# A transformer stack on one core: solves in halves, group norm by tokens, another order at the end of the recurrence core, and low weight parts ahead of the next unit's waits

### What does this kernel compute?

```python
def rwkv7_time_mix(x, ...):                      # (1, 512, 1024), 16 heads of 64
    r, k, v = xr @ w_rkv[0], xk @ w_rkv[1], xv @ w_rkv[2]
    g = jax.nn.sigmoid(xg @ g1) @ g2
    ...
    def step(S, inp):                            # one 64x64 state for each head
        sa = jnp.einsum('bhij,bhj->bhi', S, -kk_t)
        S = S * w_t[:, :, None, :] + sa[..., None] * b_t[:, :, None, :] + v_t[..., None] * k_t[:, :, None, :]
        return S, jnp.einsum('bhij,bhj->bhi', S, r_t)
    _, y = lax.scan(step, S0, xs)                # over 512 tokens
    mean = jnp.mean(y, axis=-1, keepdims=True)   # the group norm, over the 64 of a head
    var = jnp.mean(jnp.square(y - mean), axis=-1, keepdims=True)
    y = ((y - mean) * lax.rsqrt(var + GN_EPS)).reshape(B, T, C) * gn_g + gn_b
    bonus = jnp.sum(r_h * k_h * r_k, axis=-1, keepdims=True) * v_h
    return ((y + bonus.reshape(B, T, C)) * g) @ w_o
...
def reference(...):
    # first_block, two layers: half a gated feed-forward, then the time mix (layer 0) or
    # windowed attention with sinks (layer 1), then half a gated feed-forward, norms around each
    x = first_block(...)
    # second_block: two kinds of attention side by side, gated branches, final norm
    return second_block(x, ...)
```

### What was edited?

The split of a unit now computes the low part of unit n-1 before it waits for the load and the free slot of unit n, except where a unit is folded first; the high part is made in two pieces, the first 32 columns by a product with ones. The tables of the mixing stage (segments, gather tables) are made by GpSimd between four parts of the loop over the first feed-forward units. Each solve is a stage of its own for each half u, and the first half stands between the two "first" products. The group norm sums its squares by tokens, 128 tokens x 2 heads at a time, takes root and reciprocal on 128x16, copies the result out over 64 columns a head and turns it back with products by the identity. At the end of the core the order is rearranged: the gates come tile by tile between the links, the gating follows them one by one, ScalarE squares in stages of its own, and the low parts of the first gated tiles, still made by GpSimd behind their high parts, are no longer a stage. New helpers of the labels (which engine has which steps) are left out below.

```diff
@@ -200,11 +201,11 @@
         def split_unit(pool, n, i=None, fold=None):
 
 
-            if n < n_units:
+            def loaded():
                 pool.wait_ge(w_loaded[n % RS], count(16 * (n // RS + 1), i, 16 * RW // RS))
-                if n >= RW:
-                    pool.wait_ge(w_used, count(n - RW + 1, i, RW))
+
             if fold:
+                loaded()
                 fold(pool, w_raw[:, n % RS, :])
             if n:
                 pool.wait_ge(w_hi_ready, count(n, i, RW))
@@ -213,7 +214,12 @@
             if fold:
                 fold(pool, None)
             if n < n_units:
-                pool.tensor_scalar(w_hi[:, n % RW, :], w_raw[:, n % RS, :], 1.0, 0.0, ALU.mult, ALU.add).then_inc(w_hi_ready, 1)
+                if not fold:
+                    loaded()
+                if n >= RW:
+                    pool.wait_ge(w_used, count(n - RW + 1, i, RW))
+                pool.tensor_tensor(w_hi[:, n % RW, 0:HEAD], w_raw[:, n % RS, 0:HEAD], ones[:, 0:HEAD], ALU.mult)
+                pool.tensor_scalar(w_hi[:, n % RW, HEAD:], w_raw[:, n % RS, HEAD:], 1.0, 0.0, ALU.mult, ALU.add).then_inc(w_hi_ready, 1)
 
         def tile_products(pe, outs, ms, hi, lo, first, last, n, i=None, per=0, tell=None):
...
@@ -1274,16 +1281,21 @@
 
                 def fill(l, n):
                     bonus = [("bonus", k) for k, at in enumerate(BONUS_AT) if m == 0 and at == (l, n)]
-                    return bonus + [(name, m + back, *more) for name, back, *more in FILL[l, n] if exists(back)]
-
-                yield from [("first", m, p) for p in (1, 0)] * exists(0) + [("solve", m - 1)] * exists(-1)
+                    late = m == QUADS - 1 and (l, n) == (5, 3)
+                    return bonus + [(name, m + back, *more) for name, back, *more in FILL[l, n] if exists(back) and not late]
+
+                for u in two:
+                    yield from [("first", m, 1 - u)] * exists(0) + [("solve", m - 1, u)] * exists(-1)
                 if m == QUADS:
                     last, ahead = m - 1, m - 2
-                    yield from [("gq", last, 0), ("gq", last, 1), ("go", last, 0), ("go", last, 1), ("g_mean", ahead), ("link", last, 0), ("link", last, 1), ("link", last, 2),
-                                ("link", last, 3), ("g_vt", last), ("link", last, 4), ("g_var", ahead), ("link", last, 5), ("gates", 0), ("link", last, 6),
-                                ("g_rec", ahead), ("gated", 0), ("y", last, 0), ("y", last, 1), ("low", 0), ("g_rstd", ahead), ("g_bonus", last),
-                                ("gates", 1), ("gated", 1), ("g_mean", last), ("low", 1), ("out", 0), ("out", 1), ("out", 2), ("g_var", last),
-                                ("g_rec", last), ("out", 3), ("out", 4), ("g_rstd", last), ("gated", 2), ("low", 2), ("out", 5), ("out", 6), ("out", 7)]
+                    yield from [("gq", last, 0), ("gq", last, 1), ("y", ahead, 1), ("go", last, 0), ("go", last, 1), ("g_mean", ahead, 0),
+                                ("link", last, 0), ("g_mean", ahead, 1), ("g_sq", ahead, 0), ("link", last, 1), ("g_vt", last, 0), ("g_sq", ahead, 1),
+                                ("link", last, 2), ("g_vt", last, 1), ("link", last, 3), ("gate", 0), ("link", last, 4), ("g_var", ahead), ("gate", 1), ("gated", 0, 0),
+                                ("link", last, 5), ("gate", 2), ("g_rec", ahead), ("gated", 0, 1), ("high", 0, 0),
+                                ("link", last, 6), ("gate", 3), ("gated", 0, 2), ("gated", 0, 3), ("high", 0, 1), ("high", 0, 2), ("high", 0, 3),
+                                ("y", last, 0), ("g_bonus", last, 0), ("g_bonus", last, 1), ("y", last, 1), ("g_rstd", ahead), ("gates", 1), ("out", 0),
+                                ("gated", 1), ("g_mean", last), ("low", 1), ("out", 1), ("out", 2), ("g_var", last), ("g_rec", last), ("out", 3), ("g_rstd", last),
+                                ("out", 4), ("gated", 2), ("low", 2), ("out", 5), ("out", 6), ("out", 7)]
                     return
                 for l in LEVELS:
...
@@ -1441,17 +1471,17 @@
                             done = pe.matmul(x_bank[1 - p][r, chunk(n)], z_mat[r, u, n, :], invs[p][r, u, n, :], start=True, stop=True)
                     done.then_inc(*cp.tell(*st))
                 elif name == "solve":
-                    pe.wait_ge(*ca("x", m, 5, 1, 1))
+                    u = st[2]
+                    pe.wait_ge(*ca("x", m, 5, u, 1))
                     pe.wait_ge(*cv("mak_v", m, 0, 1))
-                    for u in two:
-                        for n in range(8):
-                            done = pe.matmul((one, other)[u][n // 4][:, n % 4 * P:(n % 4 + 1) * P], turned[:, u, n, :], mixed_a[:, u, n, :],
-                                             start=True, stop=True)
+                    for n in range(8):
+                        done = pe.matmul((one, other)[u][n // 4][:, n % 4 * P:(n % 4 + 1) * P], turned[:, u, n, :], mixed_a[:, u, n, :],
+                                         start=True, stop=True)
                     done.then_inc(*cp.tell(*st))
                 elif name == "gq":
                     u = st[2]
-                    pe.wait_ge(*cv("solve", m, u))
-                    pe.wait_ge(*ca("solve", m, u))
+                    pe.wait_ge(*cv("solve", m, u, 0))
+                    pe.wait_ge(*ca("solve", m, u, 0))
                     tokens((one, other)[u], u, [(lambda p, j, q: solved[half(p), u, slot(j, q), CH:], beside)]).then_inc(*cp.tell(*st))
                 elif name == "go":
...
                 elif name == "g_bonus":
                     banks = x_bank if m == QUADS - 1 else one
-                    pe.wait_ge(*(cv("g_rstd", m - 1, 1) if m == QUADS - 1 else cv("mrb", m + 1, 1)))
-                    for u in two:
+                    for u in st[2:] or two:
+                        if m < QUADS - 1:
+                            pe.wait_ge(*cv("mrb", m + 1, 1))
+                        else:
+                            pe.wait_ge(*(ca("g_vt", m, 1) if u else ca("g_var", m - 1, 0)))
                         done = pe.matmul(banks[u][:], spread[0:HEADS, 2 * m + u, :], head_a[0:HEADS, :], start=True, stop=True)
...
@@ -1559,29 +1592,35 @@
                     if m < QUADS - 2:
                         pe.wait_ge(*ca("a_tok", m + 2, 1))
                     elif m == QUADS - 2:
-                        pe.wait_ge(*ca("g_vt", QUADS - 1, 1))
+                        pe.wait_ge(*ca("g_vt", QUADS - 1, 0))
                     for u in two:
-                        done = pe.matmul(sums[0:HEADS, :], gather[:, 2 * m + u, 0:HEADS], r_arr[:, 2 * m + u, :], start=u == 0, stop=u == 1)
+                        k = 2 * m + u
+                        for t in range(TT):
+                            done = pe.matmul(of_tokens(sums, u, t), r_arr[:, k, t * P:(t + 1) * P], gather[:, k, 2 * k:2 * k + 2], start=True, stop=True)
                     done.then_inc(*cp.tell(*st))
                 elif name == "g_rstd":
                     banks = group_banks(m, x_bank, one)
-                    pe.wait_ge(*cv("g_rec", m, 0))
+                    pe.wait_ge(*cv("g_rec", m, 1))
                     if m < QUADS - 2:
                         pe.wait_ge(*ca("b_tok", m + 2, 1))
+                    elif m == QUADS - 2:
+                        pe.wait_ge(*cv("g_bonus", QUADS - 1, 1))
                     for u in two:
-                        done = pe.matmul(banks[u][:], spread[0:HEADS, 2 * m + u, :], s_arr[0:HEADS, 2 * m + 1, :], start=True, stop=True)
+                        for t in range(TT):
+                            done = pe.matmul(banks[u][:, t * P:(t + 1) * P], flat(s_arr[:, 2 * m:2 * m + 2, :])[:, (TT * u + t) * P:(TT * u + t + 1) * P], ident[:],
+                                             start=True, stop=True)
                     done.then_inc(*cp.tell(*st))
+                elif name == "gate":
+                    pe.wait_ge(*ca("go", QUADS - 1, m // 2, 3))
+                    done = tile_products(pe, [o[:] for o in bank[SETB]], (m,), tg_hi[:], tg_lo[:], True, True, s.n_g)
+                    done.then_inc(*((w_used, 1) if m == 3 else cp.tell(*st)))
                 elif name == "gates":
-                    if m == 0:
-                        pe.wait_ge(*ca("go", QUADS - 1, 0, 3))
-                        pe.wait_ge(*ca("go", QUADS - 1, 1, 3))
-                    else:
-                        pe.wait_ge(*cv("gated", 0, 3))
+                    pe.wait_ge(*cv("gated", 0, 3))
                     unit_products(pe, [o[:] for o in bank[SETB]], tg_hi[:], tg_lo[:], True, True, s.n_g + m)
...
 
         SEGMENTS = (1, 4, 5, 5) * 2
-        rg = Steps("rwkv_pool", [("omu", 0), ("omu", 1)] + [("segment", j) for j in range(8)] + [("fold", k) for k in each] + [("gather", k) for k in each])
-
-        def lora_pool(pool, s):
+        rg = Steps("rwkv_pool", [("omu", 0), ("omu", 1)] + [("segment", j) for j in range(8)] + [("gather", k) for k in each] + [("fold", k) for k in each])
+
```

(84 more changed lines are left out.)

19 lines of the change are left out of this document (12 added, 7 removed).

### Where does the old version spend its time?

One profiled execution on the slowest core, in us unless ns is written; L12 is line 12 of the kernel. 1 busy time (PEld: TensorE's weight loads), 2 busy tenths in 40 slices (PEclk: granted clock), 3 DMA queues, 4 the chain that ended last, 5 costly groups with the idle time before them and its releaser, 6 DMA issues.

```text
span 2788.8 us, 47900 instructions
## 1 busy us (share of the span) xinstructions
PE 2663.7 (96%) x17900; PEld 2163.5 (78%) x17900; DVE 1129.7 (41%) x1659; ACT 637.2 (23%) x1220; POOL 1773.3 (64%) x1795
## 2 busy tenths in 40 slices
PE   8999998988987999999999999999999999999998
PEld 6888876767775788888888888778888878777777
DVE  3333047874554533320633311776333234122354
ACT  2111025423432211100311101443111111354211
POOL 6777676773321577776677776676777757645565
PEclk9999999989998999999999999999999999999998
DMA  4333322210000233333233333432333323322212
GB/s 139 95 95 97 94 72 80 76 54 4 4 4 15 73 88 94 98 95 95 76 95 97 94 95 88 154 122 69 98 97 95 95 76 97 88 61 68 82 46 80
DMA packets 116792, 225.94 MB, mean 81 GB/s; under 512 B 13088, under 2 KB 13856, under 8 KB 115616
## 3 DMA queue, kind: packets, MB, share of 16 engines
q1 hardware_dynamic: 114624, 209.46, 26.5%
q10 hardware_dynamic: 2016, 14.22, 1.4%
HBM read 221.53 MB, written 2.10 MB: 80 GB/s over the span
## 4 chain that ended last, share of the span: by engine, by line
PE 85%; DVE 8%; issue 3%; ACT 2%; POOL 2%; DMA 0%; SPq 0%; POOLq 0%; DVEq 0%; ACTq 0%
PE bank L224 21%; PE bank L226 21%; PE bank L225 21%; DVE h L749 1%; PE bank L1423 1%; PE bank L347 1%; PE bank L1954 1%; PE bank L261 1%; PE bank L262 1%; PE bank L265 1%; DVE x_lo L1177 1%; PE bank L1438 1%; PE bank L2388 1%; PE bank L2571 1%; DVE x_lo L647 1%
## 5 line engine op out<-in xcount | busy, mean ns | idle before, releaser
L211 POOL TENSOR_TENSOR w_lo<-w_raw,w_hi 128x512 fp32r<-128x512 f32 x778 | 1048.3, 1347 | 752.9 <-PE bank L226 588.9
L224 PE MATMUL bank<-x_hi,w_hi 128*128 128x512 f32 x1848 | 728.6, 394 | 3.1 <-DVE x_lo L1811 2.1
L226 PE MATMUL bank<-x_hi,w_lo 128*128 128x512 f32 x1848 | 727.9, 394 | 0.0
L225 PE MATMUL bank<-x_lo,w_hi 128*128 128x512 f32 x1848 | 723.1, 391 | 0.0
L216 POOL TENSOR_SCALAR w_hi<-w_raw 128x512 fp32r<-128x512 f32 x778 | 579.1, 744 | 5.1 <-DMA w_raw<-weights 5.1
L224 PEld LDWEIGHTS bank<-x_hi,w_hi 128*128 128x128 f32 x1848 | 348.3, 188 | 82.5 <-issue 3.4
L225 PEld LDWEIGHTS bank<-x_lo,w_hi 128*128 128x128 f32 x1848 | 347.8, 188 | 77.5 <-issue 0.2
L226 PEld LDWEIGHTS bank<-x_hi,w_lo 128*128 128x128 f32 x1848 | 348.3, 188 | 75.3
L705 DVE TENSOR_TENSOR f<-bank,rstd 128x512 f32<-128x512 f32 x88 | 56.7, 686 | 595.3 <-PE bank L226 587.6
L226 PE MATMUL bank<-mid_hi,w_lo 128*128 128x512 f32 x656 | 257.9, 393 | 0.0
L224 PE MATMUL bank<-mid_hi,w_hi 128*128 128x512 f32 x656 | 256.7, 391 | 0.0
(11 more groups left out here) (470 smaller groups left out, 3710.5 us busy)
## 6 DMA issues: line engine op xcount, KB each, us to landing
w_raw<-weights SPq DMA_DIRECT2D x778, 256.0 KB, 2.6
ada_w<-ada_in ACTq DMA_DIRECT2D x8, 1536.0 KB, 6.9
h<-xT SPq DMA_DIRECT2D x4, 512.0 KB, 7.0
out<-f SPq DMA_DIRECT2D x8, 256.0 KB, 2.2
mask_b<-mask_b_in ACTq DMA_DIRECT2D x1, 640.0 KB, 4.5
spread<-spread_in SPq DMA_DIRECT2D x1, 512.0 KB, 8.0
window<-window_in ACTq DMA_DIRECT2D x1, 512.0 KB, 3.9
masks<-masks_in SPq DMA_DIRECT2D x1, 320.0 KB, 7.7
```

Source lines behind the costliest of these rows:

```text
L211: pool.tensor_tensor(w_lo[:, (n - 1) % RW, :], w_raw[:, (n - 1) % RS, :], w_hi[:, (n - 1) % RW, :].bitcast(F32), ALU.subtract).then_inc(w_ ...
L224: pe.matmul(outs[m], w_hi[:, s, c], hi, start=first, stop=False)
L225: pe.matmul(outs[m], w_hi[:, s, c], lo, start=False, stop=False)
L226: done = pe.matmul(outs[m], w_lo[:, s, c], hi, start=False, stop=last)
```

### How long did it take before?

| what | value |
|---|---|
| time, median of 3 | 2783.91 us (2780.73 to 2784.9) |
| the profiled execution | 2790.69 us, its span 2788.8 us |
| TensorE (PE) busy | 2663.7 us, 96% |
| GpSimd (POOL) busy | 1773.3 us, 64% |
| VectorE (DVE) busy | 1129.7 us, 41% |
| ScalarE (ACT) busy | 637.2 us, 23% |
| chain that ended last | PE 85%, DVE 8%, issue 3%, ACT 2%, POOL 2% |
| granted TensorE clock, mean | 0.98 of full speed |

### What was expected?

Where the change acts, TensorE was taken as the bound and its waits as the price; 2 + 6 + 4 + 9 + 1 = 22 us, taken as 20, gave 2764 us, range 2752 to 2775.

### What happened to the run time?

Faster: a run takes 1.1% less time than it did.

| | before | after |
|---|---|---|
| time, median of 4 | 2784.4 us (2780.73 to 2786.23) | 2757.77 us (2748.4 to 2760.02) |
| ratio after to before, 95% interval | | 0.989 [0.9872, 0.9908] |
| profiled execution | 2790.69 us, span 2788.8 | 2758.67 us, span 2756.6 |
| PE / DVE / POOL busy | 2663.7 / 1129.7 / 1773.3 us | 2652.5 / 1062.2 / 1972.6 us |

A forecast was written before the change was run, and what follows sets the result against it.

The forecast's parts named there:

- the sum of 22 us: Whole kernel: start 2, mixing stage 6, recurrence loop 4, core's end 9, halved solve 1; taken as 20 us.
- The term for the end of the core: End of recurrence core: reordered gating and second y, shorter group-norm matmuls and earlier output products save about 9 us.
- 1 more for the halved solve: Core's tail: the halved solve's first copy overlaps its second half, saving under 1 us, counted as 1.
- the reciprocal shrinks to almost nothing: Recurrence core: 3.35 us reciprocal becomes nearly nothing on 16 columns of 128 rows, plus a spreading copy estimated at 1.5.
- 4 us inside the loop over the quads: Recurrence loop: two of the cheaper reciprocals, with the shorter matmuls around them, give about 4 us.
- the halved solve costs nothing inside the loop: Recurrence loop: halving the solve gains about nothing, as it delays the second "first" product there.
- the mechanism named for a slower outcome: Three quads: 1.9 us solve half delays masks (5.7 us) while new waits eat all savings; about 2790 us, slower 0.03.
- The 2 us at the start: Kernel start: first low part no longer waits behind the next unit's load; about 2 us saved.
- the 6 in the mixing stage: Mixing stage: gather tables moved to first feed-forward, about 4 us; tables ahead of the fold and other low-part waits, 2.

### Why was the prediction right in its range, and which of its steps were wrong?

**The outcome.** The kernel went from 2784.4 to 2757.8 us, 26.6 less. 2764 was forecast, with 2752 to 2775 as the range: direction and range held, but the sum of 22 us behind them, taken as 20, did so by errors that cancelled: 24 us instead of 10 at the end of the core, a loss of 3.2 instead of a gain of 4 in the loop before it. That the time fell inside the range was in part luck.

**The main cause** is the end of the recurrence core, and there the new order together with the new group norm: the two take 24.0 us off it, the order with the old norm 10.3, the new norm in the old order 2.8 to 4.0. Medians, and in brackets what the trace takes from the copy of the last solve's second half to the first sum of squares of the output product's second half, in us:

| | old norm | norm by tokens |
|---|---|---|
| old order | 2784.9 [98.2] (the kernel before) | 2786.0 [94.2] (norm alone); 2778.6 [95.3] (with all else of the change) |
| new order | 2773.3 [87.9] (with all else of the change) | 2757.8 [74.2] (the change) |

Undoing the order alone gives 20.8 us back, undoing the norm alone 15.5, and the time of the kernel before with the norm by tokens alone shows no gain. The stretch from the last solve to the output product went from 104 us with TensorE busy 86.8 to 80 us with 79.2 (windows of one trace each).

**The term for the end of the core was mis-sized.** It took 9 us, and 1 more for the halved solve: most of a 5.9 us wait for y, and a few shorter products. The traces gave 24. Two things were left out. First, that wait was only a third of the idle time there: by the stretches, 17.2 us of TensorE's idle time became 0.8. Second, the clock. Before, TensorE ran 27.3 us of this stretch at 1.2 GHz, after 3.4. That half clock can follow a wait, and costs time, was shown in the changed kernel with the old norm: a wait of 2.90 us stood behind the old reciprocal, and TensorE then ran 17 us at half clock; with that wait filled by three products that nothing reads, half clock at the core's end fell from 23.9 to 6.8 us and the time from 2773.3 to 2765.4. So about half of what the old norm costs in the new order (7.9 of 15.5 us) is clock. By the same rate, an estimate, 23.9 us less at half clock (27.3 before, 3.4 after) make 11 of the 24 us. In the kernel before, the rate was not confirmed: with products in three of its waits half clock there fell to 10.2 us with 17 products, 6.4 us more than the waits could hold, and to 17.1 us with 8, but the times, 2785.4 and 2783.5 us, cannot be told from before. How much of the 24 us is clock therefore stays an estimate.

The Trainium skill, "TensorE: Matmul & The Clock Gate", section "What's actually happening", says that half rate is the default state of TensorE's clock and that its activity releases it; this case's traces agree in that the granted clock was 0.50 behind the unfilled wait and 0.80 in the 17 us behind the filled one.

**That the reciprocal shrinks to almost nothing, held.** 3.34 us on 16x512 became 0.25 us on 128x16 and a copy of 0.69, less than the 1.5 us estimated for it. The Trainium skill, "VectorE: DVE Perf Modes", section "First, the fixed hardware budget", says that the reciprocal is an iterative operation with a repeat count; the trace agrees that it is dear for each element in a partition, 3341 ns for 512 where a copy of 1024 takes 694.

**That this gives 4 us inside the loop over the quads, was wrong.** Between the two traces the loop gave 3.2 us back instead; the halved solve of the next paragraph costs more than that. With the norm by tokens alone the time was 2786.0 us against 2784.9, and the loop of that trace, 236.7 us, lies among the 234.7 to 238.3 of the three with the old norm. The reciprocal held VectorE for 3.35 us each time, but in the loop before TensorE had waited only 1.3 us for it, in two waits:

```profile
PE bank L1572 <- DVE r_and_a L1789: 1.3, 2, 0.7
```

The time of an engine was taken for time on the path.

**That the halved solve costs nothing inside the loop, was wrong too,** and the mechanism named for a slower outcome is the one that ran: half a solve ahead of the second "first" product (these open the next quad) delays the masked matrix, and the three passages from quad to quad take 1.9, 1.5 and 1.6 us longer than before, with a wait of 0.85 us for the masked matrix at each. With both halves behind both first products again these waits are gone and the passages 0.2, -0.5 and 1.0 us longer than before; the time, 2753.4, is lower by less than the scatter. Its size was 5.0 us, or 4.3 by TensorE's gap between the two inverses, where 5.7 were named; that it would eat all savings did not happen.

**The 2 us at the start and the 6 in the mixing stage** are in the trace: 2.2 us by 20 us into the kernel, and 6.2 more when the core begins. The other traces bear it out: the core begins at 606.3 to 610.1 us in the four with the old split of the weights and the old places of the tables, and at 597.8 to 600.5 in the five with both new, 9.0 us earlier in the mean. With the old split alone it begins at 602.6 us, with the old places alone at 601.2: undone singly they cost about 3 and 2 us there, less than together, so each in part stands in for the other, as far as single traces tell. At the end neither loss shows: the times are 2758.1 us with the old split and 2754.5 with the old places, though there TensorE again waits 3.6 us for a low part, and the runs of one of these kernels lie 5 to 12 us apart. The moved tables also got cheaper: the eight operations of 128x16 take 0.33 us each in the feed-forward stage, where they took 0.82 in the mean in the mixing stage. By the medians too some 6 us of the gain belong to neither order nor norm: with the old order the rest of the change is 6.3 us ahead of before, and the norm adds nothing there.

### What carries over to other kernels?

Count every wait of the bounding engine in a stretch, not the longest one, and read the granted clock beside them: a wait can cost more behind it than it lasts, as here one of 2.9 us with 7.9 behind it. Two edits that clear the same stretch should be priced together, as here a cheaper operation was worth 0 in the old order and 15.5 us in the new. A long operation on another engine counts by the wait that it causes, not by its length; and a product moved ahead on the bounding engine delays all that feeds from the one behind it.

### What did the runs show of the hardware that was not expected?

- One wait of 2.90 us was followed by 17 us at half clock, though TensorE was busy 16.05 us of them (862 to 879 us, granted 0.50). Three products into an unread bank in that wait made the kernel 7.9 us faster.
- The reciprocal took 3341 ns on 16x512 and 254 on 128x16, so spreading its elements over partitions saved VectorE more than the copy afterwards cost (694 ns for 128x1024).
- Half clock also came without such a wait: in the changed kernel TensorE ran at 1.2 GHz from 857.7 to 861.1 us, though it had been busy 8.67 of the 9 us before, with no pause over 0.4 us.
- The same small GpSimd operation (128x16) took 320 to 1281 ns in the mixing stage and 326 to 332 ns in the feed-forward stage.
- GpSimd's extra head piece of 32 columns takes 352 ns a unit on average, 274 us in sum, and GpSimd is busy 199 us longer in all. With the old split, without the head piece but with the low part again behind the next unit's load, the time is the same (2757.8 and 2758.1 us).
